# Gate and up weights of 32 experts read in another row order, with the norm's scale and the turned tokens to match

### Which function is being tuned?

```python
h = rmsnorm(x, norm_ffn_g) * (1 + sc2) + sh2
# router: one of 4 groups, then the top 2 of its 8 experts, a gate weight for each
x = x + g2 * hier_moe(h, ...)

def run_block(args):          # a block of slots, all of one expert e
    xb, e = args
    hid = jax.nn.silu(xb @ w_gate[e]) * (xb @ w_up[e])   # w_gate, w_up: 1024 x 512
    return hid @ w_down[e]                               # w_down: 512 x 1024
```

### Which lines change?

Partition p now holds rows 8 p to 8 p + 7 of a gate or up weight, which are neighbours in DRAM. The transposes take every eighth column of the gathered tokens, and scale and shift are brought into the same order: ScalarE stores both (128 x 8 values) to DRAM in the router stage, waits for the stores, and reads them back as eight neighbours a partition. VectorE waits for these reads ahead of the first block.

```diff
 # router stage, ScalarE
+            for n, of in enumerate((k.gain[:, KC:2 * KC], k.mod[:, 3 * KC:4 * KC])):
+                act.dma_start(k.row_gain_dram[n].rearrange("(c p) -> p c", p=P), of,
+                              allow_slow_non_contiguous=True).then_inc(row_gain_out, 16)
             high_part(nc, ws[:, 0], wr[:, :, :]).then_inc(split, 1)
+            act.wait_ge(row_gain_out, 32)
+            for n in range(2):
+                act.dma_start(k.row_gain[:, n, :], k.row_gain_dram[n].rearrange("(p c) -> p c", c=KC),
+                              allow_slow_non_contiguous=True).then_inc(k.row_gain_in, 16)
             act.wait_ge(ex_in, 1)
             nc.scalar.activation(gex[:, :, :], gex[:, :, :], ACT.Exp).then_inc(ex_done, 1)
 # load_gate, and load_up in the same way
-    eng.dma_start(k.wg[s][:, :, :], k.ins["moe_w_gate"][turn_of(e)].rearrange("(c p) n -> p c n", p=P)).then_inc(k.g_in[s], 16)
+    eng.dma_start(k.wg[s][:, :, :], k.ins["moe_w_gate"][turn_of(e)].rearrange("(p c) n -> p c n", c=KC)).then_inc(k.g_in[s], 16)
 # experts_stage
-    gain, shift = k.gain[:, KC:2 * KC], k.mod[:, 3 * KC:4 * KC]
+    gain, shift = k.row_gain[:, 0, :], k.row_gain[:, 1, :]
 # X(n)
-                    last = nc.tensor.transpose(xt_ps[:, c, :], xg[:, c * P:(c + 1) * P],
+                    last = nc.tensor.transpose(xt_ps[:, c, :], xg[:, :].rearrange("b (q c) -> b c q", c=KC)[:, c, :],
                                                k.const("ident")[0:BLOCK, 0:BLOCK])
 # VectorE, ahead of turned(0)
+            dve.wait_ge(k.row_gain_in, 32)
```

More of the change, by code:

```diff
@@ L946, in router_stage @@
             "mask_ready", "pos_done", "hot", "tab_done", "tables16", "dve_step"))
-        split = k.sem("r_split")
+        split, row_gain_out = k.sem("r_split"), k.sem("row_gain_out")
         desc_g, desc_e = rows[:, 0:GROUPS], rows[:, GROUPS:NL]
@@ L1134, in load_gate @@
     s = e % WEIGHT_SLOTS
-    eng.dma_start(k.wg[s][:, :, :], k.ins["moe_w_gate"][turn_of(e)].rearrange("(c p) n -> p c n", p=P)).then_inc(k.g_in[s], 16)
+    eng.dma_start(k.wg[s][:, :, :], k.ins["moe_w_gate"][turn_of(e)].rearrange("(p c) n -> p c n", c=KC)).then_inc(k.g_in[s], 16)
 def load_up(k, eng, e):
     s = e % WEIGHT_SLOTS
-    eng.dma_start(k.wu[s][:, :, :], k.ins["moe_w_up"][turn_of(e)].rearrange("(c p) n -> p c n", p=P)).then_inc(k.u_in[s], 16)
+    eng.dma_start(k.wu[s][:, :, :], k.ins["moe_w_up"][turn_of(e)].rearrange("(p c) n -> p c n", c=KC)).then_inc(k.u_in[s], 16)
 def load_down(k, eng, e):
@@ L2847, in mixer_program @@
         k.att_stored = nc.alloc_semaphore("att_stored")
+        k.row_gain, k.row_gain_in = k.sb("row_gain", [P, 2, KC]), nc.alloc_semaphore("row_gain_in")
+        k.row_gain_dram = nc.dram_tensor("row_gain_order", (2, D), F32, kind="Internal").ap()
         k.x_natural, k.normed_stored = nc.alloc_semaphore("x_natural"), nc.alloc_semaphore("normed_stored")
```

### What did one profiled run look like?

The page is one execution under the profiler, slowest core; times in us unless marked ns, Lnnn a source line. Parts: engine busy times, 40 slices in busy tenths (PEclk is TensorE's granted clock), DMA queues, the critical chain, the costliest instruction groups (busy, mean ns, idle before and its releaser), DMA issues. The chain is left out here.

```text
span 2984.8 us, 40399 instructions
## 1 busy us (share of the span) xinstructions
PE 2587.9 (87%) x15847; PEld 1414.9 (47%) x15847; DVE 1663.8 (56%) x2973; ACT 899.1 (30%) x1334; POOL 562.5 (19%) x492
## 2 busy tenths in 40 slices
PE   5999683989799995887999799989899899899878
PEld 3555342545355552443444477435545545545533
DVE  5885875222133226783999866434734734834843
ACT  5110502112122223333522255223523513513510
POOL 1111032000000002443421000002402402402413
PEclk8999795999899997998999899999999999999999
DMA  8553859699999994210022100421011011010042
GB/s 228 195 186 105 335 181 358 223 377 375 381 360 370 372 333 170 75 36 29 29 78 99 50 1 1 149 92 36 1 64 36 1 64 36 1 64 29 1 185 97
DMA packets 185104, 433.08 MB, mean 145 GB/s; under 512 B 26416, under 2 KB 35888, under 8 KB 184816
## 3 DMA queue, kind: packets, MB, share of 16 engines
q1 hardware_dynamic: 158112, 365.39, 34.3%
q0 software_dynamic: 10176, 32.78, 3.5%
q10 hardware_dynamic: 16656, 32.66, 3.1%
HBM read 371.85 MB, written 58.93 MB: 144 GB/s over the span
## 5 line engine op out<-in xcount | busy, mean ns | idle before, releaser
L1245 PE MATMUL m_gu<-conv_y,m_xT 128*64 128x256 f32 x1024 | 234.3, 388 | 21.3 <-DMA arena<-in_moe_w_up 19.1
L1247 PE MATMUL m_gu<-arena,m_xT 128*64 128x256 f32 x1024 | 234.3, 388 | 0.0
L1323 DVE TENSOR_TENSOR m_hid<-m_sg,m_gu 64x256 f32<-64x256 f32 x96 | 39.6, 413 | 339.7 <-ACT m_sg L1293 339.7
L2496 POOL TENSOR_TENSOR y_A<-steps,consts 128x1024 f32<-128x1024 f32 x32 | 64.5, 2014 | 848.6 <-POOLq L2280 697.8
L1247 PEld LDWEIGHTS m_gu<-arena,m_xT 128*64 128x64 f32 x1024 | 143.3, 140 | 73.7 <-issue 15.4
L1267 PE MATMUL m_y_ps<-arena,m_hidT 128*64 128x512 f32 x768 | 175.4, 598 | 0.0
L140 PE MATMUL i_pj<-hT,i_ws 128*128 128x512 f16 x384 | 149.4, 389 | 22.7 <-DVE i_ws L410 22.7
L1245 PEld LDWEIGHTS m_gu<-conv_y,m_xT 128*64 128x64 f32 x1024 | 143.4, 141 | 39.7 <-issue 29.0
L141 PE MATMUL i_pj<-hT,i_ws 128*128 128x512 f16 x384 | 149.2, 389 | 0.0
L142 PE MATMUL i_pj<-hT,i_ws 128*128 128x512 f16 x384 | 149.0, 388 | 0.0
L141 PE MATMUL s_pj<-hT,arena 128*128 128x512 f16 x384 | 148.0, 385 | 0.0
(11 more groups left out here) (504 smaller groups left out, 6422.5 us busy)
## 6 DMA issues: line engine op xcount, KB each, us to landing
arena<-in_moe_w_down SPq DMA_DIRECT2D x32, 2048.0 KB, 21.8
arena<-in_moe_w_up SPq DMA_DIRECT2D x22, 2048.0 KB, 24.7
conv_y<-in_moe_w_gate SPq DMA_DIRECT2D x22, 2048.0 KB, 20.7
hT<-in_moe_w_gate SPq DMA_DIRECT2D x10, 2048.0 KB, 20.9
hT<-in_moe_w_up SPq DMA_DIRECT2D x10, 2048.0 KB, 23.4
conv_y<-in_ada_w SPq DMA_DIRECT2D x8, 2048.0 KB, 7.9
x_tok<-in_ada_w ACTq DMA_DIRECT2D x6, 2048.0 KB, 12.7
slot_out<-m_y ACTq DMA_DIRECT2D x96, 128.0 KB, 6.2
```

Source lines behind the costliest of these rows:

```text
L1245: g = nc.tensor.matmul(gu_ps[i][g_rows, 0:FFN // 2], lhsT=xT[:, c, :], rhs=k.wg[e % WEIGHT_SLOTS][:, c, cols], start=c == 0, stop=c == KC - 1)
L1247: u = nc.tensor.matmul(gu_ps[i][u_rows, 0:FFN // 2], lhsT=xT[:, c, :], rhs=k.wu[e % WEIGHT_SLOTS][:, c, cols], start=c == 0, stop=c == KC - 1)
L1323: nc.vector.tensor_tensor(hid[:, i, :], sg[:, i, :], gu_ps[i][u_rows, 0:FFN // 2], ALU.mult) \
L2496: nc.gpsimd.tensor_tensor(A[:, s], per_head(k.adt, t, P), k.const("after").unsqueeze(1).to_broadcast([P, HPG, P]), ALU.mult) \
```

### How fast was the old version?

| | |
|---|---|
| time, median of 3 runs | 2991.51 us (2989.92 to 2991.55) |
| the profiled execution | 2986.61 us, its span 2984.8 us |
| mean granted TensorE clock | 0.935 |
| TensorE matmul busy | 2587.9 us (87%) |
| VectorE, ScalarE, GpSimd busy | 1663.8, 899.1, 562.5 us |
| DMA of the whole program | 433.08 MB in 185,104 packets, 145 GB/s |
| load of an up weight (2 MB), issue to landing | 24.7 us median |
| load of a gate weight (2 MB) | 20.7 us |
| load of a down weight (2 MB) | 21.8 us |
| store of half a block's result (128 KB) | 6.2 us |
| gate and up products, first and last start | 521.5 and 1129.7 us |

### What was predicted before the run?

TensorE was taken to bound the expert stage while weights keep up, the DMA rate some 250 us of it. 2991.5 - 22.5 (rate gain) + 5 (round trip) gave near 2974 us, 8 times in 10 between 2950 and 2998.

### Faster or slower?

Slower: a run takes 0.61% more time than it did.

The kernel takes 3009.95 us after the change (median of 5 runs, 3005.70 to 3012.94) and 2991.51 us before (5 runs, 2988.52 to 2994.79). The ratio is 1.0061, with a 95% interval of 1.0046 to 1.0075: slower by 18 us. The profiled execution took 3012.94 us, its span is 3011.1 us, the mean granted clock 0.934. Single executions scatter by a few microseconds: the two profiled ones lie 26.3 us apart, the medians 18.4. Of the 26.3 us, 22.6 are there by the end of the stage of the experts; the rest arises in the second block, which the change does not touch.

The account below looks back on a forecast made before the run.

Parts of the forecast that it names:

- The limit: Expert stage: DMA rate limits some 250 us at 381 GB/s; TensorE waits 29.8 us for up weights, with lower clock around them.
- The gain by the rate: Expert stage: 390 to 400 GB/s when saturated, 3 to 5%, saving 20 to 25 us through waits and clock.
- The strided transposes: Transposes of gathered tokens: weight loads at a stride of 32 bytes were taken to cost nothing.
- the sum: Whole kernel: 2991.5 - 22.5 + 5, near 2974 us; 22.5 us is the gain in the expert stage.
- the price of the round trip: Router stage: small pieces land 15 us after issue, the router ends a few microseconds later, put at 5 us.
- the strongest way to the other side: Router stage: stores land after 30 us, router ends 20 us later, gathers slow, rate's gain used up: 3003 us.

### Why was the prediction wrong?

The change was forecast to save about 17 us (2974 us, between 2950 and 2998); the kernel became 18 us slower, 3009.95 us. The main cause is the round trip of the norm's scale and shift through DRAM, which ScalarE waits for ahead of the router's first exponential. It delays that exponential from 490.56 to 521.36 us and the first gate product from 521.5 to 544.0 us. With the round trip moved to an idle place of ScalarE 130 us earlier and all else as in the changed kernel, the time was 2985.36 us, against 2989.73 us for the kernel before on that chip; that difference is within the noise.

**The limit was read rightly.** The prediction said that weight transfers set the pace in part of the expert stage, and that TensorE's 29.8 us of waits for up weights, with the lower clock around them, are what can be won. With the changed row order the same waits were 24.8 us, the granted clock over the stage 0.98 instead of 0.97. The cause of the waits was right; how much of them a better rate wins back was not.

**The gain by the rate was sized at about double.** The prediction put 390 to 400 GB/s in place of 381 and took 20 to 25 us from it: 8 to 12 us of waits and as much again through the clock. It had the rate from one window of 5 us at 420 GB/s, near the end of the stage. The two windows before that one do not bear it out:

```profile
1120.00:1125.00 5.00, 5.00 (x36) 2.31 (x34) 1.89 (x6) 0.00 (x0) 0.92 (x1) 1.00 1.03 408
1125.00:1130.00 5.00, 5.00 (x48) 3.15 (x44) 0.41 (x1) 1.66 (x2) 0.00 (x0) 1.00 1.01 345
```

The three average 391 GB/s (the last number of a line). With the changed order two saturated windows show 387 and 392 GB/s, but the mean over 300 us of the stage is 384 GB/s after and 377 before: a gain of 2%, not 3 to 5%. Without the strided transposes, and with the round trip out of the way, the expert stage lasted 599.1 us instead of 608.2, a gain of 9.1 us. The waits for up weights fell by 5.6 us, to 24.2. TensorE needed 3.8 us less for the same instructions, as its granted clock was 0.98 instead of 0.97. It waited 2.3 us less for hidden values, and 2.5 us for gathers, which it had not waited for inside the stage before. So the waits gave about half of what was put down for them, and the clock less. By the times the new order with plain transposes was 12.6 us faster than the kernel before, against 22.5 us in the sum.

One thing that stood in the way is seen in the landings: the median gather of tokens takes 8.8 instead of 7.0 us and the median store of results 8.3 instead of 6.2 us. It is the weight order that does this: with the round trip alone and the old order the figures were 7.0 and 6.3 us, with the new order and plain transposes the gathers took 9.2 us. In the router stage the packets show how queues share a DMA engine. In 14 us with both queues full there were 531 packets of weights and 531 of small stores, and 1,322 against 1,330 where the weights came in pieces of 2 and 4 KB. The Trainium skill, "DMA: Bandwidth & Descriptors", section on queues, rings and completion order, says that each DMA engine goes round the queues that have work and changes only at packet boundaries. The trace agrees, with 531 to 531. That a gather pays for the size of its neighbours' packets in the same way fits the longer landings, but its own packets were not followed.

**The strided transposes were priced at nothing, and cost 8 us.** The transposes load the gathered tokens into TensorE as weights. At a stride of 32 bytes such a load took 200 ns instead of 140, the eight transposes of a block 1.04 instead of 0.66 us. The Trainium skill, "SBUF — State Buffer", section on Door 1, says that accesses that each fall into a new line of 16 bytes pay a penalty, and that float32 is free only within four elements. At a stride of eight elements the trace agrees, with 200 ns against 140. In steady blocks, 11.84 us long with either kind, this only fills a wait of 0.29 us that followed. Over the stage this does not hold: the strided kind kept TensorE busy for 14.7 us more and filled 11.1 us of waits for hidden values, and 3.3 us of waits for gathers and 0.8 us of waits for up weights came in. Plain transposes were 7.6 us faster by the trace and 8.3 us by the times (2977.11 against 2985.36 us).

**The step that turned the sign is the price of the round trip.** It was put at 5 us, with the stores landing 15 us after issue. The second landed 40.2 us after it, and the round trip cost 22.8 us. The prediction had named this path as the strongest way to the other side, with a landing of 30 us and a router 20 us late, and gave any loss of over 0.2% a chance of 0.17, though none of the rows that it read priced a four-byte store. Its 3003 us for that path does not follow from its own terms: 2991.5 us and 20 us, with the rate's gain used up, make 3011.5 us, which is near the 3009.95 measured.

Two things make the 40 us. The first is the turns. From 496 to 514 us of the changed kernel 516 small pieces passed beside 516 weight pieces, most of them 16 KB long, which is 0.56 us for each small piece of an engine. When the weights' queue ran dry at 514 us, 680 small pieces, a third of all, passed in 2 us. With the round trip added alone to the kernel before, 684 passed in 4 us beside 2 KB pieces. The second is that both queues nearly stop several times while such stores are under way. In that kernel the core moved 69 GB/s from 502 to 508 us, where the kernel before ran at 386 GB/s without a stop; the second store landed after 31.9 us, and the kernel took 16.1 us more. With the stores moved to the projection stage they still took 22.0 us: 6 us of them a stop, and 7 us from the last small piece to the landing. What makes the queues stop is not shown. The Trainium skill, "DMA: Bandwidth & Descriptors", section on specifications, says that pieces under 512 bytes are written by read-modify-write. No run here shows whether that is behind the stops.

By medians over the kernel before, the new row order with plain transposes and the round trip moved early gives -12.6 us; the strided transposes add 8.3 us, to -4.4 us; and the round trip at its place in the router stage adds the difference to +18.4 us, that is 22.8 us. The last term is a remainder, and two figures bear it out. The first gate product moves by 24.6 us, from 519.4 us with the round trip out of the way to 544.0. And with the old order the round trip alone costs 16.1 us, where the exponential is late by 7.6 us less. With ScalarE's wait for the stores put behind the exponentials, but the stores still in the router stage, the loss over the kernel before was 7.6 us: the exponential was on time, and the end of the stage was not.

### What carries over to other kernels?

A change of layout needs its small helpers priced as closely as its large transfers: count the pieces that each DMA engine gets and what they take turns with, look for a measured landing of a store of that shape, and ask which instruction stands behind the wait in the same engine's program, not only who needs the data (here VectorE first needed it near 519 us, while the exponential that it held up was due at 490.56 us). Place such a round trip in a stage where its engine is idle. And longer pieces in one queue are paid for by short transfers in others, so look at the landing times of what is latency bound before counting the rate as won.

### What did the runs show of the hardware that was not expected?

- A store of 1,024 four-byte pieces to DRAM lands late, though its pieces are fast: with few other pieces in the queues 1,257 passed 16 engines in 2 us, but the second of two such stores landed 22.0 us after issue, 7 us after its last piece. In the changed kernel the last piece was through by 517 us and the landing came at 519.2. Read back as runs of 32 bytes over idle queues the same 4 KB landed in 1.6 us.
- Such stores also hold up the loads beside them. While 1,330 small pieces passed beside pieces of 2 and 4 KB, the core moved 264 GB/s in those 14 us, where the same stretch of the kernel before ran at 391 GB/s.
- The rate of a full weights' queue by the size of its pieces: 386 GB/s with 2 KB pieces (kernel before, 495 to 512 us), 408 GB/s with 4 KB (480 to 492 us), 426 GB/s with mostly 16 KB in the window below.
- Beside 16 KB pieces the loss of rate was small. In 504 to 514 us of the changed kernel the queue of the gate and up weights alone moved this much:

```profile
q1 hardware_dynamic: 292, 4.26, 99.5%
q10 hardware_dynamic: 292, 0.00, 1.6%
```

That is 426 GB/s with one small piece between every two large ones. In the expert stage, with down weights in 4 KB pieces, gathers and stores of results between them, the mean over 300 us was 384.
